# Two table tiles moved from the gates stage into the end of the query stage, and the row fetches of the selection stage spread anew

## Chip, cores and metric

One NeuronCore of a Trainium2 chip runs the whole kernel, an encoder block for 1024 tokens of width 1024. The time is device microseconds for one execution. Engines in the profile: PE (matmuls), PEld (its weight loads), DVE (vector), ACT (scalar), POOL (GpSimd), SP (issues DMAs). Runs of this kernel differ by about 0.3%.

## What is computed

The change lies in the second half, the PEER layer (product-key retrieval). Cut to what matters:

```python
q = (xt @ wq).reshape(T, 8, 2, 128)
s = einsum('thpe,hpke->thpk', q, keys)             # scores, 16 x 128 per token
sv, si = top_k(s, 16)
cand = sv[:, :, 0, :, None] + sv[:, :, 1, None, :]  # pairs of the two halves
tv, ti = top_k(cand, 16)                            # 16 experts of 16384 for each of 8 heads
g = softmax(tv)
a = einsum('cd,ced->ce', xb, utab[eidx])            # activations of the picked experts
out = einsum('ce,ced->cd', g * gelu(a), vtab[eidx])
```

All of it is in float32, which the kernel reaches by splitting each factor into a high and a low part and adding three matmuls (`product3`, lines 79 to 81).

## The kernel before

The tokens come in eight tiles of 128. For the last six (`DENSE`, 768 tokens) the activations are computed for **all** 16384 experts: the table `utab` is cut into 128 tiles of 128 experts, and one table tile is 48 matmuls (2 halves of 384 tokens, 8 slices of the width, 3 products), then GELU on ACT, then a store to scratch `ahead`. For the first two token tiles (`GATHERED` = 2) the picked rows of `utab` are fetched by indirect DMA instead, 256 fetches of 128 rows (512 KB each), and each is multiplied with the token's row and summed on DVE in one instruction, called a dot here (`dot`, line 1716 in selection, line 2028 in gates).

Before a table tile can be multiplied it passes four steps: SP loads it into one of two slots of `ut`; ACT copies the high part (`split`, line 1677); POOL subtracts for the low part (`low`, line 1627); PE waits for that (`ut_ok`).

Three stages matter. **Query** (`stage_query`): 16 projections and 16 matches with the keys make the scores; it ends with `match(0, 14)` and `match(1, 15)`, and each score block is stored to scratch. **Selection** (`stage_select`): DVE does the top-16 searches, one token tile after the other, while PE works through 56 table tiles, seven per token tile (`AT` = 7). **Gates** (`stage_gates`): PE does the other 72 table tiles (`BESIDE`) with 192 groups of small matmuls between them that scatter the shares into a dense matrix; DVE makes the one-hot factors, the low parts and the remaining dots. Each stage is a block at whose end all engines wait for each other.

Order in selection before the change. On ACT, in the token tile's fifth table tile (`c == AT - 3`), the Exp of the softmax waits for DVE's candidates of the **same** token tile (line 1693). On DVE the shares (lines 1803 to 1806) wait for that Exp at the token tile's end, before the next begins. On PE, from the third token tile on, the picks are transposed at the end of the **same** token tile (line 1661 waits for `sel_ok`). POOL issues the row fetches, 12 per token tile from the third on (`SOON` = 72 in all, line 1633), after the low parts, in its one queue; a fetch waits until the dot four before it has freed its buffer (`SLOTS_G` = 4). DVE does 12 dots in each such token tile, spread between the parts of the search.

Of the kernel before, what the change touches and what calls it, by code (L numbers as in the profile page):

```python
# [8 lines left out]
F32 = mybir.dt.float32  # L9
# [8 lines left out]
P = 128  # L18
# [1354 lines left out]
def stage_query(nc, S, K, T):  # L1373
# [3 lines left out]
    with ctx:  # L1377
# [14 lines left out]
            "keys_in", "u_hi", "u_lo", "w_hi", "w_ok", "mm", "q_act", "q_dve", "s_mm", "s_act", "s_dve", "back_mm", "back_ok"))  # L1392
        block = ctx.enter_context(nc.Block())
# [152 lines left out]
FIRST = AT * KT  # L1546
# [8 lines left out]
SOON = 72  # L1555
# [11 lines left out]
def stage_select(nc, S, K, T):  # L1567

    ctx = ExitStack()
    with ctx:  # L1570
# [10 lines left out]
        within = sb("within", [P, 3, PICKS])  # L1581
        places = sb("places", [P, 2, PICKS], F16)
        steps, hit = sb("steps", [P, 2, TOPK, PICKS], F16), sb("hit", [P, 2, TOPK, PICKS], F16)
        got = [K["big"][:, r, :] for r in range(SLOTS_G)]
# [4 lines left out]
        gelu_a = sb("gelu_a", [P, 2, DENSE])  # L1589
# [3 lines left out]
        small, chain_s, e_in, e_ok, sel_ok, t_mm, t_ok = (sem(n) for n in (  # L1593
            "small", "chain", "e_in", "e_ok", "sel_ok", "t_mm", "t_ok"))
# [3 lines left out]
        got_in = [sem(f"got_in{k}") for k in range(SLOTS_G)]  # L1598
# [3 lines left out]
        assert EACH * DT == SOON  # L1602

        def soon_after(c):
            return range(EACH * c // AT, EACH * (c + 1) // AT)

        @block.sync
        def _(sp):
            sp.dma_start(steps[:, :, :, :].rearrange("p a j x -> p (a j x)"), T["steps"].partition_broadcast(P)).then_inc(small, 16)
            sp.dma_start(K["iota"][:, :], T["iota"][0:NK].partition_broadcast(P)).then_inc(small, 16)  # L1610
            for n in range(KT):
                s = n % 2
                if n >= 2:
                    sp.wait_ge(sc_used, n - 1)
                sp.dma_start(sc[:, s, :, :], S["scores"][n]).then_inc(sc_in[s], 16)
                for a in range(AT * n, AT * n + AT):
                    if a >= 2:
                        sp.wait_ge(ut_ok, a - 1)
# [911 lines left out]
```

## Time and profile before

| what | value |
|---|---|
| median of 3 runs | 4016.96 us (4010.61 to 4020.88) |
| the profiled execution | 4017.86 us, span 4016.0 us |
| query, last matmul ends | 1617.0 us of the span |
| selection, first to last table matmul | 1636.5 to 2168.7 us |
| gates, first matmul | 2175.4 us |
| values stage, from about | 2880 us to the end |
| PE, DVE, ACT, POOL busy | 92%, 63%, 32%, 29% of the span |

The span is the time from the first to the last instruction; the execution's own time is 1.9 us longer. All stretches are given in us from the span's start. Matmuls are pipelined, so one takes longer than the distance to the next, and the work's pace is read from the distance between equal events.

### The profile page before, as it was taken

The numbers are of one execution on the slowest core, as the hardware profiler recorded it, in microseconds if no ns is written. First come the engines' busy times: TensorE is split into PE (matmuls) and PEld (weight loads), VectorE is DVE, ScalarE is ACT, GpSimd is POOL, SyncE is SP. The second block draws the span as 40 slices with busy tenths as digits, with TensorE's granted clock in tenths as the row PEclk, the third lists the DMA queues.
The fourth block names the chain that finished last, engine by engine and source line by source line (L and its number), as shares of the span: only waits on it lengthen the run. The fifth ranks groups of instructions, "written<-read, shape, count | busy, mean of one in ns | idle before, by whom it ended". The sixth has DMA issues, their size and how long they took to land. (4 is left out here: it accounts for less than half of the span.)

```text
span 4016.0 us, 53978 instructions
## 1 busy us (share of the span) xinstructions
PE 3706.7 (92%) x19170; PEld 3240.8 (81%) x19170; DVE 2547.7 (63%) x5738; ACT 1288.8 (32%) x2513; POOL 1182.9 (29%) x797
## 2 busy tenths in 40 slices
PE   5989899998979799898989999999889999999997
PEld 3679788886767678798988999999768888888875
DVE  5663134221664511668898888879677777777777
ACT  1110122121114311222224888878522222222220
POOL 1133121211333021245544232223153333333340
PEclk9899899999999899899999999999889999999998
DMA  5841212214754222355655999999988888887782
GB/s 188 315 143 40 83 64 70 80 64 149 238 175 161 89 78 69 129 178 192 210 183 202 294 310 306 314 294 311 296 289 288 291 292 292 292 288 286 287 303 110
DMA packets 502716, 827.71 MB, mean 206 GB/s; under 512 B 289047, under 2 KB 309783, under 8 KB 496312
## 3 DMA queue, kind: packets, MB, share of 16 engines
q1 hardware_dynamic: 111848, 371.07, 26.5%
q0 software_dynamic: 84096, 318.80, 22.3%
q10 hardware_dynamic: 306576, 135.28, 13.8%
q8 instruction: 116, 1.90, 0.2%
q14 instruction: 80, 0.66, 0.0%
HBM read 680.35 MB, written 144.70 MB: 205 GB/s over the span
## 5 line engine op out<-in xcount | busy, mean ns | idle before, releaser
L79 PE MATMUL va_fps<-va_vt_h,va_c_h 128*128 128x512 f32 x1536 | 607.0, 395 | 62.4 <-DVE va_vt_l L2253 25.2
L80 PE MATMUL va_fps<-va_vt_l,va_c_h 128*128 128x512 f32 x1536 | 604.6, 394 | 0.0
L81 PE MATMUL va_fps<-va_vt_h,va_c_l 128*128 128x512 f32 x1536 | 603.9, 393 | 0.0
L2131 POOL DMA_INDIRECT va_rows<-in_vtab,k_pick x256 | 399.0, 1559 | 649.7 <-DVE k_big L2277 567.6
L79 PE MATMUL ga_aps<-k_u_h,k_ut_h 128*128 128x384 f32 x1152 | 398.8, 346 | 1.3 <-ACTq L1927 1.3
L79 PEld LDWEIGHTS va_fps<-va_vt_h,va_c_h 128*128 128x128 f32 x1536 | 292.8, 191 | 127.7 <-issue 33.0
L81 PE MATMUL ga_aps<-k_u_h,k_ut_l 128*128 128x384 f32 x1152 | 386.6, 336 | 0.0
L80 PE MATMUL ga_aps<-k_u_l,k_ut_h 128*128 128x384 f32 x1152 | 386.2, 335 | 0.0
L1957 ACT ACTIVATE ga_first<-ga_first,ga_gs 128x128 f16<-128x128 f16 x1152 | 356.8, 390 | 66.5 <-DVE ga_first L2016 66.1
L2277 DVE SCALAR_TENSOR_TENSOR k_big<-va_rows,va_coef,k_big 128x1024 f32<-128x1024 f32 x254 | 320.1, 1280 | 58.2 <-DMA va_rows<-in_vtab,k_pick 57.6
L79 PE MATMUL se_aps<-k_u_h,k_ut_h 128*128 128x384 f32 x896 | 310.0, 346 | 37.7 <-POOL k_ut_l L1627 37.7
L81 PEld LDWEIGHTS va_fps<-va_vt_h,va_c_l 128*128 128x128 f32 x1536 | 292.7, 191 | 61.7
L80 PEld LDWEIGHTS va_fps<-va_vt_l,va_c_h 128*128 128x128 f32 x1536 | 293.3, 191 | 60.8
L2218 ACT ACTIVATE va_vt_h<-va_vt 128x1024 fp32r<-128x1024 f32 x128 | 135.3, 1057 | 576.6 <-PE va_fps L81 388.7
L80 PE MATMUL se_aps<-k_u_l,k_ut_h 128*128 128x384 f32 x896 | 307.5, 343 | 0.0
L81 PE MATMUL se_aps<-k_u_h,k_ut_l 128*128 128x384 f32 x896 | 307.4, 343 | 0.0
L1627 POOL TENSOR_TENSOR k_ut_l<-k_ut,k_ut_h 128x1024 fp32r<-128x1024 f32 x57 | 153.6, 2696 | 308.8 <-ACT k_ut_h L1677 308.7
L79 PEld LDWEIGHTS ga_aps<-k_u_h,k_ut_h 128*128 128x128 f32 x1152 | 217.2, 189 | 1.7 <-DVEq L2001 1.7
L80 PEld LDWEIGHTS ga_aps<-k_u_l,k_ut_h 128*128 128x128 f32 x1152 | 217.6, 189 | 0.0
L81 PEld LDWEIGHTS ga_aps<-k_u_h,k_ut_l 128*128 128x128 f32 x1152 | 216.9, 188 | 0.0
L79 PEld LDWEIGHTS se_aps<-k_u_h,k_ut_h 128*128 128x128 f32 x896 | 175.2, 196 | 39.8 <-POOL k_ut_l L1627 39.8
L2014 DVE TENSOR_SCALAR ga_second<-ga_iota,k_sel 128x128 f16<-128x128 f16 x768 | 199.8, 267 | 0.1
(304 smaller groups left out, 7923.2 us busy)
## 6 DMA issues: line engine op xcount, KB each, us to landing
k_ut<-in_utab SPq DMA_DIRECT2D x129, 512.0 KB, 5.3
va_vt<-in_vtab SPq DMA_DIRECT2D x128, 512.0 KB, 6.9
va_c<-scratch_ahead SPq DMA_DIRECT2D x128, 384.0 KB, 3.5
va_wt<-scratch_gates SPq DMA_DIRECT2D x128, 384.0 KB, 5.0
hy_tab<-in_tab POOLq DMA_DIRECT2D x64, 512.0 KB, 5.7
scratch_ahead<-ga_gelu_a ACTq DMA_DIRECT2D x72, 384.0 KB, 5.7
sp_wada<-in_w_ada SPq DMA_DIRECT2D x24, 1024.0 KB, 9.1
scratch_gates<-ga_wide ACTq DMA_DIRECT2D x32, 768.0 KB, 11.8
```

The lines of the kernel that those rows point to most:

```text
L79: nc.tensor.matmul(out, w[0], x[0], start=first, stop=False)
L80: nc.tensor.matmul(out, w[0], x[1], start=False, stop=False)
L81: return nc.tensor.matmul(out, w[1], x[0], start=False, stop=last)
L1627: nc.gpsimd.tensor_tensor(ut_l[:, n % 2, :, :], ut[:, n % 2, :, :], ut_h[:, n % 2, :, :].bitcast(F32), ALU.subtract).then_inc(ut_ok, 1)
L1957: last = nc.scalar.activation(first[:, b, part, t, :], first[:, b, 0, t, :], ACT.Copy, scale=gs[:, part, at:at + 1])
L2014: v.tensor_scalar(second[:, b, t, :], iota[:, :], K["sel"][:, 1, at], None, ALU.is_equal)
L2131: nc.gpsimd.indirect_dma_start(got[:, q % SLOTS_G, :], None, vrows, picked(K, q)).then_inc(got_in[q % SLOTS_G], 16)
L2218: nc.scalar.activation(vt_h[:, s, t, :], vt[:, t % 2, :], ACT.Copy).then_inc(vt_hi, 1)
L2277: v.scalar_tensor_tensor(out=sums[:, n, :], in0=got[:, k, :], scalar=share, in1=sums[:, n, :], op0=ALU.mult, op1=ALU.add).then_inc(row_use ...
```

## The change

The first two table tiles are multiplied in the query stage, one before and one after the last match, and a third is split there. Selection still does 56 tiles, numbered from the third (`HEAD` = 2), and gates does 70. In selection, the Exp, the shares and the transposes of a token tile are moved into the next one: Exp after its second table tile (`WEIGHED`), shares in the middle of its first search (`beside_scores`, place 1), transposes before its sixth table tile (`TURNED`). The picks get a semaphore of their own (`pick_ok`). The dots in selection go from 72 to 48 (8 per token tile), with six row buffers instead of four, so gates does 208 instead of 184. The diff, cut:

```diff
+            for a in range(2 * HEAD):
+                if a >= HEAD:
+                    sp.wait_ge(ut_ok, a - HEAD + 1)
+                sp.dma_start(ut[:, a % 2, :, :], T["utab"][a]).then_inc(ut_in[a % 2], 16)
+            for k in range(2):
+                sp.wait_ge(ut_in[k], 32)
...
+            for a in range(HEAD + 1):
+                pool.wait_ge(ut_hi, a + 1)
+                if a == HEAD:
+                    pool.wait_ge(a_mm, 2)
+                nc.gpsimd.tensor_tensor(ut_l[:, a % 2, :, :], ut[:, a % 2, :, :], ut_h[:, a % 2, :, :].bitcast(F32),
+                                        ALU.subtract).then_inc(ut_ok, 1)
...
+            def ahead(a):
+                pe.wait_ge(ut_ok, a + 1)
+                for h in range(2):
+                    cut = dense_half(h)
+                    for k in range(KT):
+                        last = product3(nc, qps[:, 2 * a + h, 0:DH], (ut_h[:, a, k, :], ut_l[:, a, k, :]),
+                                        (u_h[:, k, cut], u_l[:, k, cut]), k == 0, k == KT - 1)
+                    last.then_inc(a_mm, 1)
+
             match(0, HP - 2)
+            ahead(0)
             match(1, HP - 1)
+            ahead(1)
...
+            def split(a):
+                act.wait_ge(ut_in[a % 2], 16 * (a // 2 + 1))
+                nc.scalar.activation(ut_h[:, a % 2, :, :], ut[:, a % 2, :, :], ACT.Copy).then_inc(ut_hi, 1)
+
+            def gelu(a):
+                for h in range(2):
+                    act.wait_ge(a_mm, 2 * a + h + 1)
+                    nc.scalar.activation(gelu_a[:, a, h * DH:(h + 1) * DH], qps[:, 2 * a + h, 0:DH], ACT.Gelu).then_inc(gelu_ok, 1)
+
+            split(0)
+            split(1)
             take(1, HP - 1)
             put(0, HP - 2, HP // 2 - 1)
+            gelu(0)
             put(1, HP - 1, HP // 2 - 1)
+            split(HEAD)
+            act.wait_ge(gelu_ok, 2)
+            act.dma_start(S["ahead"][0], gelu_a[:, 0, :]).then_inc(K["head_stored"][0], 16)
+            gelu(1)
+            act.wait_ge(gelu_ok, 4)
+            act.dma_start(S["ahead"][1], gelu_a[:, 1, :]).then_inc(K["head_stored"][1], 16)
             for s in range(2):
                 act.wait_ge(stored[s], 16 * (HP // 2 + 1))
 
...
+HEAD = 2
+FIRST = HEAD + AT * KT
...
-SOON = 72
+SOON = 48
+SLOTS_S = 6
...
+        got = [K["big"][:, r, :] for r in (0, 1, 2, 3, 6, 7)]
...
+        def slot_of(q):
+            return 1 + q // 2 if q < SLOTS_S else 2 + (AT * (q - SLOTS_S) + EACH - 1) // EACH
+
+        def soon_after(g):
+            return [q for q in range(SOON) if slot_of(q) == g]
...
+            sp.sem_inc(ut_in[0], 16)
+            sp.sem_inc(ut_in[1], 16)
+            load_scores(0)
+            load_table(2)
+            load_scores(1)
...
+                if q >= SLOTS_S:
+                    pool.wait_ge(dot_ok, q - SLOTS_S + 1)
+                nc.gpsimd.indirect_dma_start(got[q % SLOTS_S], None, T["urows"], picked(K, q)).then_inc(got_in[q % SLOTS_S], 16)
+
+            pool.sem_inc(ut_ok, 1)
             for n in range(KT):
-                if n == GATHERED:
-                    pool.wait_ge(sel_ok, GATHERED)
                 for c in range(AT):
-                    low(AT * n + c)
-                    if n >= GATHERED:
-                        for q in soon_after(c):
-                            fetch(EACH * (n - GATHERED) + q)
+                    if n + c > 0:
+                        low(AT * n + c)
+                    if (n, c) == (GATHERED, 1):
+                        pool.wait_ge(pick_ok, GATHERED)
+                    for q in soon_after(AT * (n - GATHERED) + c):
+                        fetch(q)
             low(AT * KT)
...
+            def turn_picks(n):
+                pe.wait_ge(sel_ok, n + 1)
+                if n > GATHERED:
+                    pe.wait_ge(t_ok, n - GATHERED)
+                for a in range(3):
+                    last = nc.tensor.transpose(tps[:, a * P:(a + 1) * P], sel[:, n % 2, a, :], K["ident"][:, :])
+                last.then_inc(t_mm, 1)
...
+                    if c == TURNED and n > GATHERED:
+                        turn_picks(n - 1)
...
+            turn_picks(KT - 1)
...
-                    if c == AT - 3:
-                        act.wait_ge(e_in, n + 1)
-                        nc.scalar.activation(e[:, :, :], e[:, :, :], ACT.Exp).then_inc(e_ok, 1)
+                    if c == WEIGHED and n > 0:
+                        exponents(n - 1)
+                    if c == TURNED and n > GATHERED:
+                        put_picks(n - 1)
...
+            exponents(KT - 1)
+            put_picks(KT - 1)
...
+                def beside_scores(place):
+                    if place == 1 and n > 0:
+                        shares(n - 1)
+                    if n > GATHERED or place >= 3:
+                        dots(1)
...
-                      lambda r, a: part(ki, r, a), HP, lambda place: dots((1, 2, 1, 1, 1)[place]))
+                      lambda r, a: part(ki, r, a), HP, beside_scores)
...
-                      lambda r, a: part(ci, r, a), PH, lambda place: dots((0, 1, 0, 1, 0)[place]))
+                      lambda r, a: part(ci, r, a), PH, lambda place: dots((0, 1, 0, 0, 1)[place]))
...
-                    dve.wait_ge(t_ok, n - GATHERED - 1)
+                    dve.wait_ge(t_mm, n - GATHERED - 1)
                 ch.link(v.tensor_tensor(sel[:, s, 0:2, :], hit[:, :, 0, :], hit[:, :, 1, :], ALU.add))
                 dots(len(todo))
+                if not dense:
+                    ch.link(v.tensor_scalar(whole[:, :], sel[:, s, 0, :], float(NK), None, ALU.mult))
+                    ch.link(v.tensor_tensor(K["pick"][:, n, :], whole[:, :], sel[:, s, 1, :], ALU.add))
+                    v.sem_inc(pick_ok, 1)
+
+            def shares(n):
+                share = sel[:, n % 2, 2, :] if n >= GATHERED else K["share"][:, n, :]
+                ch.link(v.tensor_tensor(share.rearrange("p (k h) -> p h k", h=PH), e[:, :, :],
+                                        tot[:, 1, :].unsqueeze(2).to_broadcast([P, PH, TOPK]), ALU.mult))
                 v.sem_inc(sel_ok, 1)
...
+            shares(KT - 1)
...
-                stage_query(nc, S, K, T)
-                    K["ut"], K["ut_h"], K["ut_l"] = ut, ut_h, ut_l
+                        nc.sbuf_tensor("k_ut_l", [P, 2, KT, P], F32R) as ut_l, \
+                        nc.sbuf_tensor("k_gelu_a", [P, 2, DENSE], F32) as gelu_a:
+                    K["ut"], K["ut_h"], K["ut_l"], K["gelu_a"] = ut, ut_h, ut_l, gelu_a
+                    stage_query(nc, S, K, T)
```

## Rows read from the trace of the kernel before

**Rows 1.** Windows: start:end, length, busy of PE, PEld, DVE, ACT, POOL; PEclk, DMA, GB/s.

```profile
1636.50:2168.50 532.00, 491.76 (x2703) 488.14 (x2703) 442.30 (x1849) 136.32 (x196) 246.51 (x128) 0.95 0.54 181
2185.00:2865.00 680.00, 679.38 (x4869) 656.70 (x4868) 589.78 (x2129) 557.93 (x1525) 196.42 (x179) 1.00 1.10 302
```

**Rows 2.** Timeline of ACT in selection: start, length, what, idle before and releaser.

```profile
1672.01 0.49 ACT L1688 ACTIVATE se_gelu_a<-se_aps 128x384 f32<-128x384 f32 x1 [3.61 <-PE se_aps L81]
...
1680.33 0.49 ACT L1688 ACTIVATE se_gelu_a<-se_aps 128x384 f32<-128x384 f32 x1 [3.61 <-PE se_aps L81]
...
1682.52 0.31 ACT L1694 ACTIVATE se_e<-se_e 128x128 f32<-128x128 f32 x1
```

**Rows 3.** Waits in selection's last five token tiles, 1825 to 2176: total, times, longest.

```profile
DVE k_big L1716 <- DMA k_big<-in_urows,k_pick: 41.9, 17, 5.8
...
ACT se_e L1694 <- DVE se_e L1772: 24.8, 5, 5.4
...
PE se_tps L1665 <- DVEq L1811: 22.9, 5, 4.7
...
PE se_aps L79 <- POOL k_ut_l L1627: 13.8, 5, 3.2
```

**Rows 4.** Timeline of the change from query to selection, several engines.

```profile
1613.26 3.73 PE L1436 MATMUL qu_sps<-qu_keys,qu_q 128*128 128x128 f32 x32
...
1617.93 0.38 ACTq L1485 DMA_DIRECT2D scratch_scores<-qu_sc  x1
...
1621.32 0.35 SPq L1609 DMA_DIRECT2D se_steps<-in_steps  x1
...
1634.09 4.68 POOL L1627 TENSOR_TENSOR k_ut_l<-k_ut,k_ut_h 128x1024 fp32r<-128x1024 f32 x2 [42.40 <-ACT k_ut_h L1677]
...
1636.49 0.69 PE L79 MATMUL se_aps<-k_u_h,k_ut_h 128*128 128x384 f32 x1 [19.50 <-POOL k_ut_l L1627]
```

**Rows 5.** Timeline of DVE: begin and end of the second token tile, begins of two later.

```profile
1686.81 3.20 DVE L1722 MAX8 se_kv<-se_sc 128x8 f32<-128x128 f32 x16 [0.15 <-DVE k_pick L1810]
...
1698.52 3.19 DVE L1733 MAX8 se_kv<-k_big 128x8 f32<-128x128 f32 x16
...
1729.98 0.42 DVE L1800 TENSOR_TENSOR se_sel<-se_hit 128x256 f32<-128x256 f16 x1
...
1824.25 3.19 DVE L1722 MAX8 se_kv<-se_sc 128x8 f32<-128x128 f32 x16 [0.16 <-DVE se_sel L1806]
...
1893.64 3.19 DVE L1722 MAX8 se_kv<-se_sc 128x8 f32<-128x128 f32 x16 [0.16 <-DVE se_sel L1806]
```

**Rows 6.** Groups by line, the dots: count, busy, mean ns, idle before, releaser.

```profile
L2028 DVE SCALAR_TENSOR_TENSOR ga_rows<-ga_rows,k_u_row 128x1024 f32<-128x1024 f32 x92 | 111.7, 1214 | 0.7 <-DMA ga_rows<-in_urows,k_pick 0.7
...
L1716 DVE SCALAR_TENSOR_TENSOR k_big<-k_big,k_u_row 128x1024 f32<-128x1024 f32 x72 | 107.3, 1491 | 63.7 <-DMA k_big<-in_urows,k_pick 62.2
```

**Rows 7.** Timeline: DVE's last share of selection, PE's last transposes, PE's first in gates.

```profile
2172.75 0.39 DVE L1806 TENSOR_TENSOR se_sel<-se_e,se_tot 128x128 f32<-128x128 f32 x1
2173.25 0.90 PE L1665 MATMUL se_tps<-k_ident,se_sel 128*128 128x128 f32 x3 [4.54 <-DVEq L1811]
...
2175.43 0.66 PE L79 MATMUL ga_aps<-k_u_h,k_ut_h 128*128 128x384 f32 x1 [1.28 <-ACTq L1927]
```

**Rows 8.** Timeline of ACT in gates: second GELU of three successive table tiles.

```profile
2409.92 0.49 ACT L1945 ACTIVATE ga_gelu_a<-ga_aps 128x384 f32<-128x384 f32 x1
...
2419.30 0.49 ACT L1945 ACTIVATE ga_gelu_a<-ga_aps 128x384 f32<-128x384 f32 x1 [0.48 <-PE ga_aps L81]
...
2429.11 0.49 ACT L1945 ACTIVATE ga_gelu_a<-ga_aps 128x384 f32<-128x384 f32 x1
```

**Rows 9.** DMA in gates, 2180 to 2870: packets; issues with KB and us to landing.

```profile
DMA packets 290064, 208.36 MB, mean 302 GB/s; under 512 B 248446, under 2 KB 248446, under 8 KB 289990
...
ga_rows<-in_urows,k_pick POOLq DMA_INDIRECT x90, 7.2
```

**Rows 10.** Waits in gates, 2180 to 2870, on DVE: total, times, longest.

```profile
DVE k_ut_l L2033 <- ACT k_ut_h L1934: 91.4, 35, 5.6
```

More of the change, by code:

```diff
@@ L1392, in stage_query @@
             "keys_in", "u_hi", "u_lo", "w_hi", "w_ok", "mm", "q_act", "q_dve", "s_mm", "s_act", "s_dve", "back_mm", "back_ok"))
+        ut, ut_h, ut_l, gelu_a = K["ut"], K["ut_h"], K["ut_l"], K["gelu_a"]
+        ut_in = [sem(f"ut_in{k}") for k in range(2)]
+        ut_hi, ut_ok, a_mm, gelu_ok = (sem(n) for n in ("ut_hi", "ut_ok", "a_mm", "gelu_ok"))
         block = ctx.enter_context(nc.Block())
@@ L1545 @@
 AT = 7
-FIRST = AT * KT
+HEAD = 2
+FIRST = HEAD + AT * KT
 BESIDE = NK - FIRST
@@ L1592, in stage_select @@
         sc_in = [sem(f"sc_in{k}") for k in range(2)]
-        small, chain_s, e_in, e_ok, sel_ok, t_mm, t_ok = (sem(n) for n in (
-            "small", "chain", "e_in", "e_ok", "sel_ok", "t_mm", "t_ok"))
+        small, chain_s, e_in, e_ok, pick_ok, sel_ok, t_mm, t_ok = (sem(n) for n in (
+            "small", "chain", "e_in", "e_ok", "pick_ok", "sel_ok", "t_mm", "t_ok"))
         sc_used, ut_hi, ut_ok, a_mm, gelu_ok, dot_ok = (sem(n) for n in (
@@ L1597, in stage_select @@
         ut_in = [sem(f"ut_in{k}") for k in range(2)]
-        got_in = [sem(f"got_in{k}") for k in range(SLOTS_G)]
+        got_in = [sem(f"got_in{k}") for k in range(SLOTS_S)]
         act_stored = [sem(f"act_stored{k}") for k in range(2)]
@@ L1611, in _ @@
             for n in range(KT):
-                s = n % 2
                 if n >= 2:
                     sp.wait_ge(sc_used, n - 1)
[L1615 to L1618, printed above, removed]
-                    sp.dma_start(ut[:, a % 2, :, :], T["utab"][a]).then_inc(ut_in[a % 2], 16)
+                    load_scores(n)
+                for a in range(max(3, AT * n), AT * n + AT):
+                    load_table(a)
             sp.wait_ge(ut_ok, AT * KT - 1)
-            sp.dma_start(ut[:, 0, :, :], T["utab"][AT * KT]).then_inc(ut_in[0], 16)
+            sp.dma_start(ut[:, 0, :, :], T["utab"][HEAD + AT * KT]).then_inc(ut_in[0], 16)
         @block.gpsimd
@@ L1658, in tokens @@
                         last.then_inc(a_mm, 1)
-                if n < GATHERED:
-                    return
-                pe.wait_ge(sel_ok, n + 1)
-                if n > GATHERED:
-                    pe.wait_ge(t_ok, n - GATHERED)
-                for a in range(3):
-                    last = nc.tensor.transpose(tps[:, a * P:(a + 1) * P], sel[:, n % 2, a, :], K["ident"][:, :])
-                last.then_inc(t_mm, 1)
             for n in range(KT):
                 tokens(n)
+            turn_picks(KT - 1)
         @block.scalar
@@ L1685, in tokens @@
                         act.wait_ge(act_stored[slot], 16 * (a // 2))
+                    else:
+                        act.wait_ge(K["head_stored"][slot], 16)
                     for h in range(2):
@@ L1786, in tokens @@
                 ch.link(v.tensor_tensor(by_rank(places[:, 1, :]), by_head(within[:, 0, :]), by_head(within[:, 2, :]), ALU.add))
-                dots(1)
+                if n == 0:
+                    dve.wait_ge(small, 32)
                 ch.link(v.tensor_tensor(hit[:, :, :, :], places[:, :, :].unsqueeze(2).to_broadcast([P, 2, TOPK, PICKS]),
@@ L1804, in tokens @@
                 ch.link(v.reciprocal(tot[:, 1, :], tot[:, 0, :]))
-                share = sel[:, s, 2, :] if dense else K["share"][:, n, :]
-                ch.link(v.tensor_tensor(by_rank(share), e[:, :, :], tot[:, 1, :].unsqueeze(2).to_broadcast([P, PH, TOPK]), ALU.mult))
-                if not dense:
-                    ch.link(v.scalar_tensor_tensor(out=sel[:, s, 2, :], in0=sel[:, s, 0, :], scalar=float(NK),
-                                                   in1=sel[:, s, 1, :], op0=ALU.mult, op1=ALU.add))
-                    ch.link(v.tensor_copy(K["pick"][:, n, :], sel[:, s, 2, :]))
+                share = sel[:, n % 2, 2, :] if n >= GATHERED else K["share"][:, n, :]
+                ch.link(v.tensor_tensor(share.rearrange("p (k h) -> p h k", h=PH), e[:, :, :],
+                                        tot[:, 1, :].unsqueeze(2).to_broadcast([P, PH, TOPK]), ALU.mult))
                 v.sem_inc(sel_ok, 1)
-            dve.wait_ge(small, 32)
             ch.link(v.memset(kt[:, :, 0, :], 0.0))
@@ L2378, in build @@
         K["passed"] = ctx.enter_context(nc.semaphore("passed"))
+        K["head_stored"] = [ctx.enter_context(nc.semaphore(f"head_stored{k}")) for k in range(HEAD)]
         K["last_gates"] = [ctx.enter_context(nc.semaphore(f"last_gates{k}")) for k in range(3)]
```

35 lines of the change are left out of this document (18 added, 17 removed).

## Prediction

> **What bounds the kernel now.** I read the windows first. In gates PE is busy 679.4 of 680 us at granted clock 1.00, while DVE is busy 589.8: that stage is bound by PE. In selection's table work PE is busy 491.8 of 532.0 us at 0.95 [rows 1]. The timeline of ACT then gives PE's undisturbed pace: one second GELU to the same of the next table tile is 1680.33 - 1672.01 = 8.32 us [rows 2]. 56 table tiles at that pace are 465.9 us, so selection loses 66.1 of its 532. The waits say to whom: over the last five token tiles ACT's Exp waits 24.8 us for DVE's candidates (5.0 per token tile), POOL's low part and then PE come late behind it (13.8, 2.8 each), PE's transposes wait 22.9 (4.6 each) for the shares, and DVE itself waits 41.9 (8.4 each) for fetched rows [rows 3]. PE is thus held twice per token tile by a DVE that works on the same token tile. Last the timeline between the stages: the last match ends at 1613.26 + 3.73 = 1617.0, PE then idles 19.5 us until a table tile is loaded and split twice [rows 4]; and from the last share's end, 2172.75 + 0.39 = 2173.1, gates' first matmul is 2.3 us off [rows 7].
>
> **The change, part by part.** I call S the start of selection's first table matmul, T(a) the end of table tile a, counted from S.
>
> *Query's end.* PE gets two tiles, 2 x 8.32 = 16.6 us, in the pause. Loads and splits of these stand on SP, ACT and POOL ahead of their last query work, and SP's queue has nothing else left; a low part takes 2.3 us there (4.68 for two) [rows 4], so ahead(0) finds its tile. The third split and its low part lie beside ahead(1). PE ends at 1617.0 + 16.6 = 1633.6. Behind it come one GELU of 0.49 [rows 2], a DMA issue and the change of stage. From PE's last transposes, 2173.25 + 0.90, to gates' first matmul is 1.3 us, with an ACT copy in it [rows 7]; from the last score store's issue to SP's first issue in selection is 3.4 us, with that store's landing in it [rows 4]. Between 1.3 and 3.4 I take 2.0, since the new last score store is issued before ahead(1) ends and is covered by it. S = 1635.6 against 1636.5: -0.9 us, and the two tiles are done. If the score store were not covered, S would be 1637.0. The scores for DVE are loaded ahead of the tables, and DVE's start has slack (below).
>
> *DVE's new place.* Shares of token tile n-1 stand in the middle of tile n's first search and wait for the Exp, which ACT does after table tile 7n+1. From a GELU's start to the Exp's end is 1682.52 + 0.31 - 1680.33 = 2.5 us [rows 2], so DVE passes this place at T(7n+1) + 2.5 at the earliest. For n = 1 that is 9 x 8.32 + 2.5 = 77.4 after S. A token tile without dots is 1729.98 + 0.42 - 1686.81 = 43.6 us, of which 7.4 lie ahead of the place (3.2 of maxima, and half of the 8.4 of index searches between these and the second maxima, 1698.52 - 1686.81 - 3.2) [rows 5]; with shares and picks some 38 follow, so the picks are ready at S + 115, ahead of POOL's wait for them (after the low part of tile 15, S + 120). For n = 2 the place opens at 16 x 8.32 + 2.5 = S + 135.6, and DVE is there at 115 + 7.4 = 122.6: DVE waits, not PE.
>
> *One stall.* Fetches for n = 2 use six buffers; the seventh needs dot 0, and for n = 2 the dots begin only after the second maxima. That is T(15) + 2.5 + 1.0 (shares) + 4.2 (rest of the index searches) + 3.2 (maxima) + 1.2 (the dot) = T(15) + 12.1. POOL holds this fetch ahead of the low part of tile 17. With the fetch's issue, which no row here prices and which I take as 1 us, and 2.3 for the low part, that tile is ready at T(15) + 15.5, and PE wants it at T(15) + 8.3: 7.2 us. From the fourth token tile on (n of 3 and more) the first dots stand before and at that place, and the same sum gives POOL several us of slack, so I count it once. The low end is 0 (a fetch not held), the high end two per token tile as before (the slower rival).
>
> *A pause costs more than its length.* In the 532 us PE was busy 491.8, where 465.9 of tiles and some 4.5 of transposes (five of 0.90 [rows 7]) were due: 21.4 us too much, with the granted clock at 0.95 [rows 1]. Spread over about twelve pauses (two in each of six token tiles) that is 1.8 us each, for the first matmuls at the lower of the two levels, 1.2 GHz.
>
> *DVE's load.* A full token tile took 1893.64 - 1824.25 = 69.4 us [rows 5], less 8.4 of row waits [rows 3], less 12 x 1.49 of dots [rows 6] is 43.1. With 8 dots it is 55.0, against PE's 7 x 8.32 + 0.9 = 59.1. DVE fits, so its row waits and those of PE for it go. High end: if its work stayed at 61.0, it would fall 1.9 us behind in each of five token tiles, 9.5 in all; low end 0.
>
> *The tail.* After the place at T(50) + 2.5, DVE needs 55.0 - 8.6 = 46.4 us (8.6 with the dot ahead of the place): T(50) + 48.9, where PE has ended five tiles and a transpose group later, T(50) + 42.5. Then 1.0 of shares and the 2.3 of [rows 7]: gates starts 9.7 us after PE's last tile (before: 6.7, from the stage's last matmul at 2168.7).
>
> Selection from S: 465.9 + 4.5 (transposes) + 1.8 (restart) + 7.2 + 1.8 (the stall) + 9.7 = 490.9 us, against 2175.4 - 1636.5 = 538.9: **-48.0**.
>
> *Gates.* A table tile with two groups took 2419.30 - 2409.92 = 9.38 us, one with three 9.81 [rows 8], so a group is 0.43 and a tile without groups 8.5. Two tiles fewer: **-17.0**; the 192 groups stay. Added are 24 dots of 1.21 = 29.1 us of DVE [rows 6], less two low parts. DVE's idle time here is its wait for ACT's split, 91.4 us [rows 10], which shrinks by 17 + 27 and stays positive: the dots are covered by PE, and 29 is their price if that cover is gone. Fetched data grows by 24 x 512 KB, less two tables and two stores: 10.8 MB on some 212, so 302 GB/s [rows 9] becomes 222 MB / 683 us = 326. DVE waited 0.7 us for rows [rows 6] that landed in 7.2 [rows 9]; four buffers at 208 dots in 683 us give each fetch 4 x 3.28 - 1.2 = 11.9 us. So I count nothing; low end 0, high end the rival below.
>
> The page "DMA: Bandwidth & Descriptors" of the Trainium skill, section Specifications, says that pieces under 512 B make the DMA engine read, modify and write, and puts a core's HBM limit at about 358 GB/s. Here 248446 packets are under 512 B [rows 9]; by that rule the stage stands nearer to its ceiling than 302 of 358, and the sum would come out as rival 1 below instead of 3952. The trace agrees that nearly all packets of this stage are that small; that they set a ceiling, no run here shows.
>
> **Sum.** -0.9 - 48.0 - 17.0 = -65.9. The span of 4016.0 becomes 3950.1, the profiled execution's 4017.86 becomes 3952. The median of the runs lies 0.9 lower, so I forecast **3951 us**.
>
> **Rivals.** (1) *Gates is held by DMA.* If 302 GB/s is the most this mix can move, 222 MB take 222 / 0.302 = 735 us instead of 700: +35 for -17, total 4003. For: the DMA share of 1.10 [rows 1]. Against: DVE's 0.7 us of waits; a ceiling would show in waits for rows [rows 6]. (2) *DVE becomes the bound of gates.* If its 97 idle us per 700 (589.8 of 680 busy) all belong to its order of work, gates becomes 700 + 27 = 727: total 3995. Against: 91.4 of them end with ACT's split, which PE sets. (3) *DVE still paces selection*: 9.5 us of lag, and half as much again in stalls of PE: 3965. (4) *The slower side: POOL's queue.* Each fetch now stands between two low parts and waits for a dot six earlier. If two of them hold a low part in every token tile from the third on, as the one above does, PE loses 2 x 6 x 9.0 = 108 instead of 9.0: 4050. It decides from about seven further such stalls (65.9 / 9.0). For: the wait is in POOL's queue ahead of work for PE. Against: eight dots per token tile, six buffers, and the slack found above for n of 3 and more.
>
> **Chances.** Forecast 0.70 (its own range 3938 to 3962, from no stall and no restart cost to 9.5 of lag), rival 1 0.08, rival 2 0.05, rival 3 0.12, rival 4 0.05. What a measurement can tell from no change is 0.3%, 12 us: 4005. Faster: 0.70 + 0.12 + 0.05 + half of rival 1, 0.91 at best, taken as 0.90; same 0.05; slower 0.05. The range reaches from 3935 (no stall, a tail as before, no restart) to 3990, short of rivals 1, 2 and 4.
>
> **What would show it.** Right: PE's pause at the end of query near 2 us instead of 19.5; GELUs 8.32 apart through selection with one long gap at the third token tile; no Exp wait for candidates and no transposes waiting; selection near 491 us, gates near 683 with PE busy throughout. Wrong: gates not shorter than 700 with waits of DVE for rows (1) or PE waiting for low parts there (2); gaps before POOL's low parts in several token tiles of selection (3, 4).

## The result, and the profile after

The changed kernel took **3987.5 us** (median of 5, 3986.3 to 3998.0) beside 4020.1 for the kernel before on the same chip. The ratio on record is 0.9928, 95% interval 0.9911 to 0.9946; it isn't quite the quotient of the two medians, and those below aren't either. The kernel is faster, by about 30 us where 66 were forecast. The profiled span went from 4016.0 to 3985.8, and the 30.2 us divide so: start of selection 6.3 earlier, selection 50.4 shorter (538.9 to 488.5), gates **24.9 longer** (699.8 to 724.7), values 1.6 longer. Windows of selection (before the change, then after it) and of gates after it (start:end, length, busy of PE, PEld, DVE, ACT, POOL; PEclk, DMA share, GB/s):

```profile
1636.50:2175.40 538.90, 492.87 (x2706) 488.63 (x2706) 447.03 (x1859) 137.30 (x198) 246.51 (x128) 0.95 0.53 179
1630.20:2118.70 488.50, 470.48 (x2706) 469.27 (x2706) 428.25 (x1839) 137.98 (x197) 197.68 (x104) 0.98 0.52 177
2118.70:2843.40 724.70, 694.29 (x4896) 669.64 (x4896) 629.03 (x2218) 570.17 (x1554) 237.63 (x208) 0.98 1.08 305
```

PE stands still for 18 us of selection (46 before, its end included) and for 30 of gates (under 1 before, as [rows 1] have it). PE's waits from the end of query to the start of gates (total, times, longest):

```profile
PE se_tps L1714 <- DVEq L1894: 9.0, 1, 9.0
PE se_aps L79 <- POOL k_ut_l L1688: 7.8, 1, 7.8
PE se_aps L79 <- PEq L1377: 1.4, 1, 1.4
PE ga_aps L79 <- ACTq L2010: 1.3, 1, 1.3
```

Four single waits are left where [rows 3] had two per token tile, and the 19.5 us at the end of query [rows 4] are 1.4. In gates the picture is the reverse: PE stood still 0.5 us for ACT before, and no store was late. One line of ACT's waits in gates before the change, then some of its waits after it, then PE's:

```profile
ACT k_ut_h L1934 <- issue: 7.8, 4, 3.6
...
ACT ga_first L2040 <- DVE ga_first L2099: 76.5, 63, 5.4
...
ACT k_ut_h L2017 <- issue: 18.0, 8, 3.4
ACT k_big L2022 <- DMA scratch_gates<-k_big: 15.8, 2, 8.2
ACT ga_wide L2022 <- DMA scratch_gates<-ga_wide: 15.1, 2, 7.7
```

```profile
PE ga_ps L2003 <- ACT ga_first L2040: 20.2, 10, 7.0
PE ga_aps L79 <- DVE k_ut_l L2116: 10.0, 3, 4.5
```

Four times ACT waits 7.5 to 8.2 us because the gate store that empties its buffer hasn't landed. The timeline of ACT around the first of them, and PE's next group:

```profile
2293.32 4.97 ACTq L2066 DMA_DIRECT2D scratch_ahead<-k_gelu_a  x1
...
2298.34 0.47 ACTq L2031 DMA_DIRECT2D scratch_gates<-ga_wide  x1
2298.92 1.06 ACT L2017 ACTIVATE k_ut_h<-k_ut 128x1024 fp32r<-128x1024 f32 x1 [3.38 <-issue]
...
2314.93 0.60 ACT L2022 ACTIVATE ga_wide<-ga_ps 128x512 f32<-128x512 f32 x1 [7.47 <-DMA scratch_gates<-ga_wide]
```

```profile
2319.13 1.04 PE L2003 MATMUL ga_ps<-ga_first,ga_second 128*128 128x128 f16 x8 [6.77 <-ACT ga_first L2040]
```

Here one DMA issue holds ACT for 4.97 us (the median of these issues is 0.34), the last quarter of a gate block goes out at 2298.34, its landing frees the buffer only at 2314.9, and PE pays 6.8 us. The waits called "issue" (18.0 us in 8) are of the first kind: each stands behind a DMA issue of ACT that took 2.2 to 5.0 us. DMA of gates after the change, 2119 to 2843:

```profile
DMA packets 296308, 220.94 MB, mean 305 GB/s; under 512 B 251818, under 2 KB 251818, under 8 KB 296234
...
scratch_gates<-ga_wide ACTq DMA_DIRECT2D x32, 768.0 KB, 12.1
scratch_gates<-k_big ACTq DMA_DIRECT2D x28, 768.0 KB, 12.7
ga_rows<-in_urows,k_pick POOLq DMA_INDIRECT x104, 7.5
```

The stage moves 220.9 MB (210.3 before), the rows land in 7.5 us (7.2 in [rows 9]), the store pieces in 12.1 and 12.7 (11.8 and 11.3 before), medians all.

Stages are compared by their own lengths and not by the kernel's time, since no edit touches the stretch from 400 to 800 us and its granted clock still reads 0.93 in 7 of the 19 profiles (the one before the change among them), which begin selection at 1635.1 to 1641.1 us, and 0.95 or 0.96 in the other 12, which begin it at 1623.5 to 1631.7.

### The profile page after: what moved, and what is told of

Its sections match the earlier page's. It is cut to its first block and busy times, and to the rows that moved or that the text cites. A ratio compares the mean times of both kernels' runs of the same rounds, so it can differ in the third digit from the quotient of the medians.

```text
span 3985.8 us, 53959 instructions
## 1 busy us (share of the span) xinstructions
PE 3693.5 (93%) x19170; PEld 3229.4 (81%) x19170; DVE 2550.3 (64%) x5736; ACT 1292.5 (32%) x2513; POOL 1171.8 (29%) x799
## 5 line engine op out<-in xcount | busy, mean ns | idle before, releaser
L79 PE MATMUL ga_aps<-k_u_h,k_ut_h 128*128 128x384 f32 x1120 | 391.8, 350 | 11.3 <-DVE k_ut_l L2116 10.0
L79 PE MATMUL se_aps<-k_u_h,k_ut_h 128*128 128x384 f32 x896 | 300.6, 335 | 9.2 <-POOL k_ut_l L1688 7.8
L79 PEld LDWEIGHTS ga_aps<-k_u_h,k_ut_h 128*128 128x128 f32 x1120 | 214.4, 191 | 12.3 <-DVE k_ut_l L2116 10.5
L1688 POOL TENSOR_TENSOR k_ut_l<-k_ut,k_ut_h 128x1024 fp32r<-128x1024 f32 x56 | 142.8, 2551 | 234.6 <-ACT k_ut_h L1742 234.6
L2097 DVE TENSOR_SCALAR ga_second<-ga_iota,k_sel 128x128 f16<-128x128 f16 x768 | 208.0, 280 | 0.1
L79 PE MATMUL at_cps<-k_u_h,at_w_h 128*128 128x512 f32 x448 | 184.0, 411 | 10.6 <-POOL at_w_l L696 10.6
## 6 DMA issues: line engine op xcount, KB each, us to landing
scratch_gates<-ga_wide ACTq DMA_DIRECT2D x32, 768.0 KB, 12.1
```

The costliest lines, as they stand in the source:

```text
L79: nc.tensor.matmul(out, w[0], x[0], start=first, stop=False)
L1688: nc.gpsimd.tensor_tensor(ut_l[:, n % 2, :, :], ut[:, n % 2, :, :], ut_h[:, n % 2, :, :].bitcast(F32), ALU.subtract).then_inc(ut_ok, 1)
L2097: v.tensor_scalar(second[:, b, t, :], iota[:, :], K["sel"][:, 1, at], None, ALU.is_equal)
```

## The experiments

Gates is timed from its first table matmul to the end of its last gate matmul. "Even" blocks are explained at the sixth experiment. Each row is one profile; experiment 4 leaves gates as the change has it and repeats its 724.7 with 725.1.

| rows fetched / dots | table tiles, blocks | gates us | GB/s |
|---|---|---|---|
| 184 / 184 (before) | 72 | 699.8 | 300 |
| 208 / 208 | 72 | 719.0 | 310 |
| 208 / 208 (after) | 70 | 724.7 | 305 |
| 184 / 184 | 70 | 695.9 | 299 |
| 184 / 208 | 70 | 705.4 | 295 |
| 208 / 184 | 70 | 719.2 | 307 |
| 208 / 208 | 70, even | 709.8 | 310 |
| 184 / 184 | 70, even | 692.7 | 300 |
| 184 / 208 | 70, even | 697.0 | 298 |
| 208 / 184 | 70, even | 715.1 | 308 |
| 208 / 208, 13.8 MB less of tables | 70, even | 695.7 | 297 |
| 208 / 208, stores in 768-byte runs | 70, even | 700.3 | 314 |

**1. Two store pieces per table tile.**

```diff
-                if waiting:
+                for _ in range(min(2, len(waiting))):
```

> The changed kernel, but in gates up to two waiting pieces of the scatter store are issued after a table tile instead of one. Theory (store cadence: with 70 table tiles the last piece of a 48-token block goes out only one table tile before its buffer is written again, at four of the fourteen reuses, and ACT waits there): ACT's four waits for the store (7.5 to 8.2 us each) go, PE's four long pauses (6.8, 4.5, 7.0, 4.0) with them, gates shrinks from 724.7 to about 695 and the time from 3988 to about 3960. Rival (DVE has too much work with 24 more dots): no change within 5 us, since the pauses move elsewhere. Rival (DMA is at its ceiling): no gain, gates stays at 720 to 730, since the same bytes have to pass.

Measured: 4118.2 us, ratio 1.027 (1.0249 to 1.029). The waits for stores went, and this came instead:

```profile
ACT k_ut_h L2017 <- issue: 140.7, 22, 8.9
```

```profile
PE ga_ps L2003 <- ACT ga_first L2040: 83.4, 22, 7.7
```

ACT stood still at 22 issues, 6.4 us each, now that a second piece follows a first one, and gates took 855.6. The expected remedy fell; what the four store waits cost has to be shown another way.

**2. Without the 24 rows.**

```diff
-        ROWS = (GATHERED * PICKS - SOON) // TURNS
+        ROWS = (GATHERED * PICKS - SOON - 24) // TURNS
...
```

> The changed kernel without its last 24 row fetches and dots in gates (184 instead of 208; the activations of these rows are set to 0, so that part of the output is left out). Theory (store cadence): the four waits for the store stay, perhaps shorter by 1 to 3 us each since the DMA has 12.6 MB less; gates falls only to about 705 to 715. Rival (DVE's 24 dots): gates falls to about 683 to 690, the four pauses gone. Rival (DMA ceiling): gates falls by 12.6 MB at 306 GB/s, 41 us, to about 684.

Measured: 3953.6 us, ratio 0.9854 (0.9836 to 0.9871), gates 695.9. The 24 rows cost 28.8 us of gates. That 3953.6 is 2.6 from the forecast is partly luck: gates is still 13.1 over the 682.8 forecast for it, and in this profile selection begins at 1627.1 where 1635.6 was forecast. The four store waits stay but are shorter (5.05, 5.44, 2.25, 6.59).

**3. The kernel before with 48 rows in selection, 208 in gates.**

```diff
-SOON = 72
+SOON = 48
...
```

> The kernel before with 48 instead of 72 dots in selection (at most one between the parts of the search), so gates does 208 with its 72 table tiles. Theory (store cadence): the store keeps two table tiles of room, gates stays near 700 (700 to 708, some us for the first dot that waits for its row), selection falls by some 4 x 1.5 us of DVE and its row waits in six token tiles, 25 to 60 us of 539; time 3965 to 4000. Rival (DVE's dots): gates grows to about 727. Rival (DMA ceiling): gates grows by 12.6 MB at 302 GB/s, to about 740.

Measured: 4060.3 us, ratio 1.0123 (1.0104 to 1.0143). Gates took 719.0: the rows cost 19.2 us with 72 tiles too, where no store is late and PE's waits are 12.3 us in 13 (ACT) and 3.7 in 3 (DVE). ACT's waits at its own issues went from 7.8 us in 4 to 26.7 in 11. Selection in the old order became 35.2 us longer (574.1), with DVE waiting 137.5 us for rows instead of 62.2; why fewer rows do that there was not followed up.

**4. Selection's fetches one table tile later.**

```diff
-            return 1 + q // 2 if q < SLOTS_S else 2 + (AT * (q - SLOTS_S) + EACH - 1) // EACH
+            return 1 + q // 2 if q < SLOTS_S else 3 + (AT * (q - SLOTS_S) + EACH - 1) // EACH
```

> The changed kernel with the row fetches from the seventh on one table tile later in POOL's queue. Theory (the one stall of the third token tile is the seventh fetch waiting for dot 0 ahead of the low part of tile 17): PE's wait of 7.8 us for POOL there goes, or shrinks below 2, and selection falls from 488.6 to about 480, time 3988 to about 3979. Rival (the stall comes from DVE's own lag): it moves one table tile on and stays at 5 to 8 us, time unchanged.

Measured: 3974.9 us, ratio 0.9903 (0.9887 to 0.9919); selection 479.1, and of PE's waits there POOL's is gone. 9.4 us for a wait of 7.8: the stall and the restart after it were read rightly (7.2 and 1.8 in the prediction).

**5. Dots without rows, and rows without dots.**

```diff
-        ROWS = (GATHERED * PICKS - SOON) // TURNS
+        ROWS = (GATHERED * PICKS - SOON - 24) // TURNS
...
+                if x != 24 * (j + 1) // ROWS:
+                    ch.link(op)
+                    op = v.scalar_tensor_tensor(out=got[k], in0=K["u_row"][:, 0, :], scalar=1.0, in1=K["u_row"][:, 1, :], ...
...
```

> The changed kernel with 184 fetched rows in gates instead of 208 (the last 24 rows' activations are left out), and DVE does 24 dots more there on data that is already on the chip: the work of 208 dots, the traffic of 184. With 184 dots and 184 rows gates took 695.7 us and the kernel 3953.6; with 208 and 208 gates took 724.7 and the kernel 3987.5. Theory A (DVE's time: the dots use up the slack of DVE, each later low part and gate group adds to ACT's and PE's waits): gates 715 to 725, kernel 3975 to 3987. Theory B (the rows' traffic makes the stores land later, and the store waits reach PE): gates 696 to 702, kernel 3953 to 3960. Half and half: gates about 710.

```diff
...
                         for j in rows_after(b):
-                            dot(i, j)
+                            if not spared(j):
+                                dot(i, j)
```

> The changed kernel with all 208 rows of gates fetched, and 24 of them, evenly spread, not dotted (their activations are left out): the traffic of 208, the DVE work of 184. Theory A (DVE's time): gates 695 to 702, kernel 3953 to 3960, the four store waits on ACT about as long as with 184 rows (5.05, 5.44, 2.25, 6.59). Theory B (traffic): gates 715 to 725, kernel 3975 to 3987, the four store waits back at 7.5 to 8.2.

Measured: dots alone 3964.9 us, ratio 0.988 (0.9865 to 0.9895), gates 705.4, +9.5 over 184 / 184; rows alone 3982.7, ratio 0.9925 (0.9912 to 0.9939), gates 719.2, +23.3, store waits back at 14.4 in 2 and 14.4 in 2. The traffic is the larger part by far. One thing besides the dots differs in the second run: the buffer of a row without a dot is free as soon as the row has landed, so the next fetch can go out earlier than in the changed kernel.

**6. Even blocks.** Sixteen blocks of 12 groups share two buffers, and a block leaves in four pieces, one at the end of each table tile. By the code's arithmetic, with 72 tiles a block lasts 4.5 tiles and the fourth piece goes out 3 or 4 groups before its buffer is written again; with 70 tiles it is 2 groups at blocks 4, 7, 12 and 15, just the four waits. Here blocks 1 to 14 get 4.5 tiles again, the first and the last 3.5.

```diff
-            return range(GROUPS * q // TILES, GROUPS * (q + 1) // TILES)
+            return range(upto(q), upto(q + 1))
+
+        def upto(q):
+            if 2 * q <= 7:
+                return 24 * q // 7
+            if 2 * q < 2 * TILES - 7:
+                return BLOCK + (24 * q - 84) // 9
+            return GROUPS - BLOCK + (24 * q - 12 * (2 * TILES - 7)) // 7
```

> The changed kernel with another count of gate groups per table tile in gates: blocks 1 to 14 of 12 groups again take 4.5 tiles each as they did with 72 tiles, and the first and the last block, whose buffers nobody waits to rewrite, take 3.5 tiles. The work is all there. Theory A (the four late stores follow from where the last piece of a block falls in 70 tiles, and the 24 rows reach PE mostly through them): the four ACT waits for stores go or fall under 1 us, gates 695 to 704 instead of 724.7, kernel 3960 to 3968. Theory B (the rows' traffic itself slows every tile, stores or not): the store waits go, small waits of PE for ga_first grow, gates 712 to 722 (with 72 tiles and 208 rows it was 719 without store waits), kernel 3976 to 3985.

> The changed kernel with 184 rows in gates (the last 24 rows' activations are left out) and the even blocks. With 184 rows and the blocks as they were, four store waits of 2.25 to 6.59 us on ACT left PE some 11 us of pauses, gates 695.9. The prediction's own price for two table tiles with nothing else in the way was 683. If that step was right apart from the rows and the stores: gates 681 to 687, kernel 3940 to 3946. If the store waits cost PE nothing here: gates 694 to 697, kernel 3952 to 3956.

Measured: with 208 rows 3981.7 us, ratio 0.9924 (0.9906 to 0.9943), gates 709.8; with 184 rows 3967.4, ratio 0.9877 (0.9855 to 0.9899), gates 692.7. The store waits are gone, so their cause is shown; the even blocks brought 14.9 us of gates with 208 rows, 3.2 with 184, after what they cost at the stage's ends. But 17.1 us of the rows remain, and 692.7 isn't 683 either. ACT at 208 rows, then at 184:

```profile
ACT k_ut_h L2024 <- issue: 24.8, 10, 3.5
```

```profile
ACT k_ut_h L2024 <- issue: 5.2, 3, 3.1
```

With the stores in time, ACT's DMA issues block it more often (24.8 us in 10, 18.0 in 8 before this edit). With 208 rows PE waits 20.9 us in 16 for ACT: 8.5 in ten waits between 2160 and 2780 us, each 3 to 29 us after a blocked issue, and the rest in the first 37 and the last 44 us of the stage. With 184 rows PE's waits are 7.8 us, and all but 0.2 of them lie at the two ends, where this edit puts more groups into a tile (with the blocks as they were, and the same 184 rows, PE waits for nothing in the first 180 us after its start). Between the ends PE is busy throughout:

```profile
2165.00:2790.00 625.00, 624.76 (x4477) 604.30 (x4476) 538.46 (x1944) 512.09 (x1400) 185.42 (x165) 1.00 1.10 305
```

Over the whole stage PE is busy 684.9 us there, 2.1 more than the 682.8 that the prediction counted for gates.

**7. Other issuers.** First SP issues the gate stores (blocks as in the change), two pieces behind a table load; then, with even blocks, SP issues the stores of the table tiles' activations.

```diff
+                for _ in range(min(2, len(waiting))):
+                    block, c = waiting.pop(0)
+                    sp.wait_ge(act_out, BLOCK * block + BLOCK - 1 + 5)
...
+                    sp.dma_start(S["gates"].rearrange("i j t -> j i t")[:, lo:hi, block * TW:(block + 1) * TW],
```

> The changed kernel with the gate stores issued by SP, two pieces behind a table load, instead of by ACT, one piece per table tile; the work is all there. Theory (the four waits of ACT for a store's landing, which reach PE as 22.2 us of pauses and some 7 of restarts, come from the cadence of one piece per tile in 70 tiles): the four waits go, gates comes to 695 to 702, the kernel to 3958 to 3966. Rival 1 (store bandwidth, whoever issues): the waits stay or move to the landing of the table loads, gates 720 to 740, kernel 3983 to 4003. Rival 2 (SP blocks at the issue as ACT did with two pieces, 5 to 9 us each, and its table loads come late): ACT waits for tables, gates over 740, kernel over 4003.

```diff
-                act.dma_start(S["ahead"][n + FIRST], gelu_a[:, a, :]).then_inc(act_stored[a], 16)
...
+                sp.dma_start(S["ahead"][n + FIRST], gelu_a[:, n % 2, :]).then_inc(act_stored[n % 2], 16)
```

> The even blocks with 208 rows, and in gates SP instead of ACT issues the store of each table tile's activations (behind a table load), so that ACT issues gate stores alone, one piece per table tile. All the work is there. With the even blocks and 208 rows gates took 710.0 us; ACT stood 24.8 us in 10 at an issue ahead of its split, and PE waited 20.9 in 16 for ACT's weighted rows. Theory (the rows' traffic reaches PE through ACT's own DMA issues, which block while the store ahead of them is still being taken): the issue waits go, PE's waits for ACT fall below 10, gates 694 to 702, kernel 3965 to 3972. Rival 1 (the gate piece alone blocks ACT): as before, gates 707 to 713, kernel 3976 to 3985. Rival 2 (SP's queue: table loads land late behind the other stores, as they did when SP issued the gate stores): ACT waits for tables, gates over 720, kernel over 3990.

Measured: 4057.1 us, ratio 1.0119 (1.0103 to 1.0134), gates 798.0, and 3979.4 us, ratio 0.9922 (0.9908 to 0.9935), gates 712.7. In the first, rival 2 held:

```profile
ACT k_ut_h L2030 <- DMA k_ut<-in_utab: 141.8, 24, 12.8
```

ACT now waits for tables, which land in 8.9 us (median, 6.9 before this edit) behind the stores in SP's queue. In the second ACT's issue waits were 32.7 us in 11: the gate piece alone blocks it (rival 1). In both runs the cost of the gate stores comes out at the engine that issues them: late table loads at SP, blocked issues at ACT.

**8. Dots and rows again, with even blocks.** The edits of 5 on those of 6.

> The even blocks with 184 fetched rows in gates (the last 24 rows' activations are left out) and 24 more dots on data already on the chip: the DVE work of 208, the traffic of 184. With the even blocks gates took 693.0 us for 184 and 710.0 for 208 rows. In the blocks as the change had them the same 24 dots cost 9.5 us and the same 24 rows of traffic 23.3. If the traffic's part came through the late stores alone, what is left is DVE's: gates 703 to 710 here and 693 to 698 in the next run. If the traffic acts also without late stores: gates 695 to 701 here. The kernel: 3955 to 3975.

> The even blocks with all 208 rows of gates fetched and 24 of them not dotted (their activations are left out): the traffic of 208, the DVE work of 184. If the traffic's part came through the late stores alone: gates 693 to 698. If the traffic acts also without them (ACT's blocked issues): gates 703 to 710, with issue waits of ACT near 25 us. The kernel: 3958 to 3982.

Measured: dots alone 3965.6 us, ratio 0.9882 (0.9847 to 0.9918), gates 697.0, +4.3; rows alone 3981.6, ratio 0.9924 (0.9893 to 0.9956), gates 715.1, +22.4, ACT's issue waits 26.2 in 10. So the traffic costs gates time without a late store too: with 184 dots as much as with one (22.4 and 23.3), with 208 dots less (12.8 and 19.3). With this the table holds all eight cases of rows, dots and blocks. Averaged over the four pairs each, the rows' traffic costs 19.5 us (12.8 to 23.3), the dots 3.5 (-5.3 to 9.5), the blocks' fit 7.7 (3.2 to 14.9). That 24 dots less cost 5.3 us in one pair may come from the earlier fetches of the runs with rows alone; it was not tested.

**9. Bytes or packets.** On the even blocks with 208 rows: first a table load brings 5 of its 8 parts; then twelve blocks' stores go out in runs of 768 bytes instead of 192.

```diff
-                sp.dma_start(ut[:, s, :, :], T["utab"][bass.ds(n + FIRST, 1)][0]).then_inc(ut_in[s], 16)
+                sp.dma_start(ut[:, s, 0:5, :], T["utab"][bass.ds(n + FIRST, 1)][0][:, 0:5, :]).then_inc(ut_in[s], 16)
```

> The even blocks with 208 rows, and each table load of gates brings 5 of the 8 parts of a table tile (the other 3 keep what an earlier tile left, so the activations of these tiles are not the reference's): 70 x 192 KB = 13.8 MB less traffic, about what 24 rows bring (12.6 MB), with the row fetches, the dots and the stores as they were. If a ceiling on the stage's bytes, near 310 GB/s, is what the rows ran into (220 MB / 710 us = 310): 206 MB would need 665, so PE sets the end: gates 691 to 697, ACT's issue waits from 24.8 in 10 to under 12. If it is the row fetches themselves: gates 706 to 712 and the issue waits as before. Kernel 3955 to 3985.

```diff
+                if block < 12:
+                    at = NK // 4 * (block % 4) + lo // 4
+                    act.dma_start(S["gates"].rearrange("i j t -> j i t")[:, at:at + (hi - lo) // 4,
+                                                                         block // 4 * 4 * TW:(block // 4 + 1) * 4 * TW],
+                                  wide[block % 2][:, lo:hi, :].rearrange("p (a b) t -> p a (b t)", b=4)).then_inc(done, 16)
```

> The even blocks with 208 rows; for the first 12 of the 16 blocks the gate stores go out in runs of 768 bytes instead of 192, to the same region in another order (so the gates of these blocks stand in the wrong places). The same bytes, 151000 packets fewer of 252000. If the small packets set the ceiling: the rate passes 310 GB/s over the blocks 0 to 11, the issue waits go, gates 691 to 697. If bytes do: gates 706 to 712. Kernel 3955 to 3985.

Measured: 3961.1 us, ratio 0.9872 (0.9845 to 0.9899), gates 695.7, and 3971.4 us, ratio 0.9896 (0.9865 to 0.9927), gates 700.3. Both relieve the stage. Windows of its middle 600 us: the even blocks, then less of the tables, then the wide stores:

```profile
2150.00:2750.00 600.00, 589.85 (x4220) 568.62 (x4219) 531.91 (x1878) 485.12 (x1322) 201.02 (x177) 1.00 1.10 317
```

```profile
2150.00:2750.00 600.00, 598.51 (x4302) 578.91 (x4300) 542.07 (x1917) 495.98 (x1352) 216.74 (x180) 1.00 1.09 302
```

```profile
2150.00:2750.00 600.00, 598.52 (x4291) 579.03 (x4291) 542.44 (x1923) 495.22 (x1353) 207.58 (x181) 1.00 0.95 322
```

PE is busy throughout in both, with all 208 dots. The issue waits went from 24.8 us in 10 to 3.9 in 2 and to 4.0 in 2. ACT's DMA queue in these windows, even blocks and then wide stores, with the landing of a store:

```profile
q10 hardware_dynamic: 222609, 64.88, 52.5%
...
scratch_gates<-k_big ACTq DMA_DIRECT2D x25, 768.0 KB, 11.9
```

```profile
q10 hardware_dynamic: 79236, 65.67, 33.2%
...
scratch_gates<-k_big ACTq DMA_DIRECT2D x26, 768.0 KB, 7.6
```

The same 65 MB take 33.2% instead of 52.5% of the DMA engines' time. So bytes and short runs both weigh on the stage. That it is the DMA engines' time which runs out is argued, not shown: the share of all queues hardly moves when the tables are cut (1.10 to 1.09), though the waits go. A ceiling on bytes alone it isn't, since 322 GB/s cost PE nothing where 317 did. The page "DMA: Bandwidth & Descriptors" of the Trainium skill, section Specifications, says that transfers under 512 B are read, modified and written; the wide stores agree that they cost more (52.5% and 33.2% for the same bytes), without showing how.

**10. Put together.** 60 rows in selection on the later fetch; then the even blocks and a later first dot added; then SP as issuer of the activations' stores in gates.

```diff
-SOON = 48
+SOON = 60
...
-            return range(ROWS * b // GROUPS, ROWS * (b + 1) // GROUPS)
+            return range(ROWS * max(b - 2, 0) // (GROUPS - 2), ROWS * max(b - 1, 0) // (GROUPS - 2))
```

> The fetch one table tile later (which gave selection 479.1 us and the kernel 3974.9), and 60 rows in selection instead of 48, so 196 in gates instead of 208. If the gates' loss goes with the rows (29 us for 24), gates is about 710, 14 less. In selection DVE has 2 dots of 1.91 us more per token tile, 3.8 us, against 44.2 / 7 = 6.3 us of waiting for the Exp: selection stays at 479 to 482, and the kernel comes to 3961 (3955 to 3966). Rival: the dots come off DVE's place again or the fetches hold POOL's low parts with ten per token tile and six buffers: selection 490 to 510, kernel 3972 to 3990.

> The version that the runs point to, all the work in it: the even blocks, the selection's fetch one table tile later, 60 rows in selection and 196 in gates, and the first row of gates dotted only after two groups. Selection 479 to 487. Theory A: gates 688 to 696, kernel 3935 to 3948. Theory B: gates 702 to 708, kernel 3950 to 3960. In either case faster than both kernels.

> The version with even blocks, the later fetch, 60 rows in selection and the first dot after two groups, and SP as the issuer of the activations' stores in gates. That version without the last point took 3958.2 us, its gates 692.6, with 13.3 us in 5 of ACT at an issue and 7.3 in 6 of PE waiting for ACT. Theory: gates 684 to 689, kernel 3949 to 3955. Rival 1: no change, 690 to 695, 3955 to 3962. Rival 2: gates over 700, kernel over 3965.

Measured: 3972.1 us, ratio 0.9903 (0.9887 to 0.9918), selection 486.7, gates 713.5; 3958.2, ratio 0.9862 (0.9842 to 0.9881), gates 692.3; 3953.5, ratio 0.9853 (0.9838 to 0.9868), gates 694.3. In the first, two more dots per token tile made selection 7.6 us longer than with 48, between what was expected and its rival: PE waits 3.4 us for POOL once, the tail is 2.3 longer, and DVE waits for the Exp in three token tiles instead of seven. The slack of 6.3 us per token tile in the expectation was an average over this line of the changed kernel:

```profile
DVE se_tot L1889 <- ACT se_e L1766: 44.2, 7, 19.1
```

The seven waits are 19.1, 13.6 and 9.4 us and then four of 0.5, so from the fifth token tile on DVE has next to nothing to spare. A dot took 1.67 us on average in this run's selection (1.90 in the changed kernel, 1.49 in [rows 6]). The last two beat both kernels and can't be told apart, so SP as issuer adds nothing that shows.

## Why the prediction was half right

**The pause at the end of query: right.** PE waits 1.4 us where 2.0 were taken. Of the 6.3 us by which selection starts earlier, 4.9 were there before query's last matches (match(0, 14) begins at 1608.3, in [rows 4] at 1613.3), so the change itself gave 1.4 where 0.9 was forecast.

**Selection, -48.0: right,** 50.4. The one stall was 7.8 (7.2 forecast), and experiment 4 takes it away at its named cause. The tail from PE's last tile to gates was 11.2 (9.7). What is left of selection was counted too long: without the stall, in experiment 4, first to last table matmul is 467.9 us where 465.9 + 4.5 + 1.8 = 472.2 stood, so errors cancel in part. DVE's dots were mis-sized, 8 x 1.90 = 15.2 us instead of 11.9, and covered by a hair: of DVE's slack of 4.1 us per token tile about 0.5 is left from the fifth on. Rivals 3 and 4 didn't occur.

**Gates, -17.0: wrong; this step failed.** It said that the 24 dots are covered by PE, and of their fetches "so I count nothing". Gates became 24.9 us longer, 41.9 off: PE stood still for 30.4 us, and was busy 11.5 longer than the forecast 682.8 at a granted clock of 0.98 where the stage read 1.00 before. The dots' half held roughly (3.5 us on average, up to 9.5). The traffic's half didn't: 12.6 MB more cost 12.8 to 23.3 us, by late stores where a block's last piece leaves little time, and otherwise by ACT's blocked issues and at the stage's ends. That these issues hold PE is read from the order of the waits; no run took them away without taking traffic away too or making its packets fewer. Two tiles fewer also shortened that time at four blocks, which the sum had not looked at. That leaves 692.7 with neither, against 682.8 (699.8 - 17.0) forecast, and experiment 6 has the other 10: 7.8 of waits, nearly all at the stage's ends, and 2.1 of PE's busy time. So the price of the two tiles was right to 2 us of PE's work; what failed is that nothing was counted for the traffic and for the stores' time.

**Rival 1, at 0.08, named the resource.** It was set aside because "a ceiling would show in waits for rows". That was the false inference. The rows have four buffers and DVE waited 7.0 us for them in all (3.9 for the first); the stores shared the stage's traffic with them, and the delay came out there. Its price, 735 at 302 GB/s, was 10 too high: the stage moved at 305 here and up to 314 in an experiment, so 302 was no limit. **Rival 2** (DVE as the bound, 727) fits the 724.7 of gates and not the runs: with the traffic taken away and the dots kept, gates is 705.4 or 697.0.

**The range.** 3987.5 lies inside 3935 to 3990, by luck: its slow end was drawn short of rivals 1 and 2, the only ones that put a loss in gates, and it was in gates that the time was lost. Two small slips in the sums carry nothing: 115 + 7.4 is 122.4, and DVE's idle time per 700 us of gates is 93 by the numbers beside it, not 97.

## What to carry to other kernels

Price added traffic by every transfer that runs beside it, not by the wait of its own consumer: here the first to be late was a store whose buffer two tiles fewer had tightened, then the engine that issues the stores. A stage whose bound engine reads 99.9% busy can be a few per cent from its next bound; adding load to a second resource there must be priced at its edge. An average wait is no slack: here 44.2 us in 7 were three long waits and four of 0.5. When the number of steps changes, run through the rhythm of buffers and steps again.

## What the hardware showed unexpectedly

- A DMA issue can hold ACT: one 768 KB store behind another 6.4 us on average (140.7 in 22); with one piece per tile it was 24.8 in 10, and 3.9 in 2 with 13.8 MB less traffic in the stage.
- The DMA share of gates reads 1.10 before the change, where PE lost nothing, and 1.10 with even blocks and 208 rows, where ACT lost 24.8 us at its issues: this share alone doesn't tell the edge.
- The same dot takes 1.90 us on average in selection and 1.23 in gates after the change. The trace shows what goes with it: of the 48 dots in selection, 20 overlap one of POOL's subtractions (line 1688) by 1.1 to 2.2 us and take 2.2 to 3.3, their overlap plus 1.08 each time; the other 28 overlap by at most 0.2 and take 1.23. In time the dot made no headway beside POOL's subtraction. One such pair:

```profile
1834.80 2.39 POOL L1688 TENSOR_TENSOR k_ut_l<-k_ut,k_ut_h 128x1024 fp32r<-128x1024 f32 x1 [5.01 <-ACT k_ut_h L1742]
1834.93 3.33 DVE L1790 SCALAR_TENSOR_TENSOR k_big<-k_big,k_u_row 128x1024 f32<-128x1024 f32 x1 [0.16 <-DVE se_sel L1892]
```
